# Hybrid encoder block on eight cores: heads interleaved with the scan, mix folded into the input projection, weights cast by DMA at the start

**Trace summary.** How to read it: one execution, slowest core, us unless ns; L and a number is a source line. 1 busy time by engine, 2 the same in 40 slices (tenths; PEclk the granted TensorE clock), 3 DMA queues, 4 the chain that set the end, 5 groups by cost and what they waited for, 6 DMA issues and landing times.

```text
span 2807.4 us, 42508 instructions; the slowest of 8 cores (2762.5 to 2807.4 us)
## 1 busy us (share of the span) xinstructions
PE 2089.0 (74%) x11536; PEld 1064.0 (38%) x11632; DVE 1116.9 (40%) x3017; ACT 1053.4 (38%) x2595; POOL 391.7 (14%) x558
## 2 busy tenths in 40 slices
PE   0288678687668599788792685977859769988986
PEld 0235335335325253333342353443534425433432
DVE  1336536536536412423423146263462622244243
ACT  3335525526515432212114247374473723111121
POOL 0001201201201201221211003020030200122122
PEclk9997688687769699999995797987979879999998
DMA  8244452565564204334434110010100021344343
GB/s 206 97 91 64 80 84 64 124 140 118 128 135 82 68 9 156 120 129 142 137 114 156 38 39 1 1 39 1 39 1 1 2 68 53 121 150 144 127 142 105
DMA packets 221961, 246.81 MB, mean 88 GB/s; under 512 B 117537, under 2 KB 139041, under 8 KB 221601
## 3 DMA queue, kind: packets, MB, share of 16 engines
q1 hardware_dynamic: 205090, 224.65, 29.8%
q0 software_dynamic: 4608, 16.78, 1.5%
q10 hardware_dynamic: 12032, 2.66, 0.4%
HBM read 201.54 MB, written 42.50 MB: 87 GB/s over the span
## 4 chain that ended last, share of the span: by engine, by line
PE 53%; DMA 13%; DVE 12%; issue 9%; ACT 8%; SPq 1%; DVEq 1%; POOL 1%; ACTq 1%; POOLq 0%
PE ps L346 51%; DVE arena L327 6%; ACT arena L309 5%; DMA arena<-w_in 4%; DMA wsc<-arena 4%; ACT arena L331 3%; DMA arena<-wsc 2%; PE ps L351 2%; DVE arena L333 2%; DVE arena L319 2%; DVE arena L312 2%; DMA arena<-x 1%; DVEq L158 1%; POOL arena L312 1%; DMA arena<-w_out 1%
## 5 line engine op out<-in xcount | busy, mean ns | idle before, releaser
L346 PE MATMUL ps<-arena 128*128 128x512 bf16 (+5 forms) x10768 | 2011.2, 341 | 433.2 <-DVE arena L312 132.5
L346 PEld LDWEIGHTS ps<-arena 128*128 128x128 bf16 x10864 | 1000.9, 103 | 1417.2 <-issue 695.3
L327 DVE SCALAR_TENSOR_TENSOR arena<-arena,ps 128x512 f32<-128x512 f32 (+2 forms) x960 | 485.4, 539 | 874.0 <-PE ps L346 418.9
L312 POOL TENSOR_TENSOR arena<-arena 128x128 bf16<-128x128 bf16 (+3 forms) x480 | 355.3, 752 | 2165.6 <-ACT arena L309 1197.2
L309 ACT ACTIVATE arena<-ps 128x512 f32<-128x512 f32 (+2 forms) x640 | 272.5, 426 | 759.3 <-PE ps L346 663.8
L309 ACT ACTIVATE arena<-ps,arena 128x128 bf16<-128x128 f32 (+2 forms) x640 | 280.4, 470 | 426.3 <-PE ps L346 368.4
L331 ACT CAST arena<-ps 128x512 bf16<-128x512 f32 (+1 forms) x352 | 179.2, 509 | 357.2 <-PE ps L346 308.7
L351 PE MATMUL ps<-arena 128*128 128x128 bf16 x768 | 112.4, 272 | 266.7 <-DVE arena L319 151.5
L319 DVE TENSOR_SCALAR arena<-arena 128x128 bf16<-128x128 f32 (+5 forms) x465 | 167.0, 394 | 266.2 <-DMA arena<-w_in 173.1
L309 ACT ACTIVATE arena<-arena 128x256 bf16<-128x256 bf16 (+4 forms) x462 | 217.3, 501 | 76.5 <-DVE arena L319 23.5
L327 DVE SCALAR_TENSOR_TENSOR arena<-arena 128x1 f32<-128x1 f32 (+3 forms) x540 | 184.0, 346 | 137.6 <-ACT arena L309 75.7
(11 more groups left out here) (16 smaller groups left out, 124.0 us busy)
## 6 DMA issues: line engine op xcount, KB each, us to landing
arena<-wsc SPq DMA_DIRECT2D x64, 1024.0 KB, 5.8
arena<-x SPq DMA_DIRECT2D x64, 512.0 KB, 7.1
arena<-w_in SPq DMA_DIRECT2D x160, 128.0 KB, 3.5
arena<-wsc SPq DMA_DIRECT2D x8, 2560.0 KB, 11.0
arena<-w_in SPq DMA_DIRECT2D x64, 256.0 KB, 3.7
arena<-wsc SPq DMA_DIRECT2D x64, 256.0 KB, 3.0
y<-arena POOLq DMA_DIRECT2D x32, 512.0 KB, 5.8
wsc<-arena SPq DMA_DIRECT2D x112, 128.0 KB, 2.5
```

The source lines that it names most:

```text
L312: sc.add(eng, lambda e: e.tensor_tensor(out.ap, a.ap, b.ap, op), reads=[a, b], writes=[out])
L327: sc.add(eng, lambda e: e.scalar_tensor_tensor(out.ap, a.ap, sa, bap, op0, op1), reads=r, writes=[out])
L346: ins = e.matmul(out.ap, l.ap, rh.ap, start=(i == 0), stop=(i == n - 1))
```

**Starting point.**

- device time, median of three: 2789.33 us (2786.19 to 2800.51)
- profiled execution, span of the slowest core: 2807.4 us
- TensorE busy: 2089.0 us (74%), 11536 matmuls
- VectorE busy: 1116.9 us (40%)
- ScalarE busy: 1053.4 us (38%)
- GpSimd busy: 391.7 us (14%)
- mean granted TensorE clock, cores of the two dies: 0.876 and 0.873
- chain that ended last, by engine: PE 53%, DMA 13%, DVE 12%, issue 9%, ACT 8%
- DMA traffic: 246.81 MB

**Reference program.**

```python
h = rms_norm(x, norm_pre_g)
u_a, z_a, q, k, v, o, z_b, gates, g_a, g_b = split(h @ w_in)
# A: four channel groups, centred means over windows 2/4/8/16 minus the token
pooled = multiscale_pool(u_a)
mixed = einsum('bsgc,gcd->bsgd', pooled, pool_mix_w)      # 256x256 per group
y_a = mixed * pool_scale * silu(z_a)
# B: 4 heads of 256, forward and backward scan, chunks of 128 tokens
q, k = silu(depthwise_conv5([q, k]) + bias)
#   C_t = f_t C_{t-1} + i_t k_t v_t^T;  n_t = f_t n_{t-1} + i_t k_t
#   h_t = (q_t C_t) / max(|q_t . n_t|, 1)
hb = rms_per_head(h_fwd + h_bwd) * mlstm_norm_g
y_b = hb * sigmoid(o) * silu(z_b)
merged = sigmoid(g_a + b0) * (y_a @ w_pp) + sigmoid(g_b + b1) * (y_b @ w_pm)
out = x + rms_norm(merged @ w_out, norm_post_g)
```

**Change tried.** The program is restructured. Weights come in laid out as they are used, in float32; GpSimd's queue issues one casting DMA of up to 1 MB for each piece, HBM to HBM, all of them before its other work. The pre-norm gain is multiplied into x instead of the weights. While the scan of head h runs, its steps are interleaved with values and scores of that head (computed once for both directions), the projections and convolutions of head h+1, and gates, norm and transposes of head h-1. The state's sum column travels in the same matmul as the state. The convolution's bias and SiLU are one ScalarE instruction. The mix is multiplied into the pooling projection's weights once (`fuse_unit`), and the neighbour blocks of the pooling are 8 columns wide. The next sequence's normalisation runs inside the last stage. A read of a PSUM bank by one engine now also waits for reads of it by another.

```diff
-                        pairs.append((rowb[0:1, cg * 128:(cg + 1) * 128], rowb[0:1, 2048:2560]))
-                        act(tb, pb, AF.Tanh, scale=0.5)
-                        stt("dve", dst, tb, 1.0, pb, ALU.add, ALU.mult)
...
-                        for dc in range(2):
-                            mm(psN[dr][:, dc:dc + 1], [(ks[:, dc * 128:(dc + 1) * 128], vtok[:, t, 256:257])])
...
-                    mm(psM, [(wmx[:, oh, pgp * 2 + kc, :], pooledT[:, pgp * 2 + kc, gc]) for kc in range(2)])
...
+            if k[0] == "ps":
+                for r in s.rd.get(k, ()):
+                    if r.eng != eng:
+                        s._dep(op, r)
...
+WSHAPES = {"qk": (8, 2048), "v": (4, 2048), "oz": (4, 4096), "za": (8, 1024), "p3": (8, 4096),
+           "out": (1, 8192), "gate": (1, 128), "mix": (1, 2048), "ut": (8, 1024)}
+
+
...
+        def cast_piece(name, j, a, b):
+            def go():
+                dma("pool", b_d[name][j][:, a:b], w_d[name][j][:, a:b], [], [("w", name, j, a // 2048)])
+            casts.append(go)
+        def cast_all(name, j):
+            n = WSHAPES[name][1]
+            for a in range(0, n, 2048):
+                cast_piece(name, j, a, min(n, a + 2048))
...
+        cast_all("qk", 0); cast_all("qk", 1); cast_all("gate", 0); cast_all("v", 0)
+        cast_all("qk", 2); cast_all("qk", 3); cast_all("oz", 0); cast_all("v", 1)
+        cast_all("mix", 0)
+        for r in range(8):
+            cast_all("ut", r)
+        cast_all("qk", 4); cast_all("qk", 5); cast_all("oz", 1); cast_all("v", 2)
+        cast_all("qk", 6); cast_all("qk", 7); cast_all("oz", 2); cast_all("v", 3)
+        for c in range(8):
+            cast_all("za", c)
+        cast_all("oz", 3)
+        for c in range(8):
+            cast_all("p3", c)
+        cast_all("out", 0)
+        def docast(n=1):
+            for _ in range(n):
+                if casts:
+                    casts.pop(0)()
+
+        docast(2)
+        dma("pool", masks.ap, cd[:, C_MF:C_MB + 1], [], [masks])
+        docast(2)
+        dma("pool", poolM.ap, cd[:, C_POOL:C_POOL + 12], [], [poolM])
+        dma("pool", poolE.ap, cst_d[:, C_EDGE * 128:C_EDGE * 128 + 64].rearrange("p (a b) -> p a b", b=8), [], [poolE])
+        docast(200)
...
+        def make_diag(h, kind):
+            for j_ in range(2):
+                cg = kind * 8 + h * 2 + j_
+                for j in range(5):
+                    o = P_CW + cg * 5 + j
+                    ts("pool", diag[kind][:, j_ * 5 + j], identf, par[:, o:o + 1], None, ALU.mult)
+
+        def qk_units(h, kind, bank):
+            units = []
+            dst = qT[h % 2] if kind == 0 else kT
+            def proj(j, g):
+                def go():
+                    pb = psv(bank())
+                    mm(pb, [(wqk[kind][:, j, c], xT[:, c, g * 512:(g + 1) * 512]) for c in range(8)])
+                    cp("act", qkpre[:, j, 2 + g * 512:2 + (g + 1) * 512], pb)
+                return go
+            def conv(j, g):
+                def go():
+                    cg = kind * 8 + h * 2 + j
+                    pb = psv(bank())
+                    mm(pb, [(diag[kind][:, j * 5 + k], qkpre[:, j, g * 512 + k:g * 512 + k + 512]) for k in range(5)])
+                    act(dst[:, j, g * 512:(g + 1) * 512], pb, AF.Silu, bias=parc(P_CB + cg))
+                return go
+            for j in range(2):
+                pr = [proj(j, g) for g in range(NG)]
+                cv = [conv(j, g) for g in range(NG)]
+                for g in range(NG):
+                    units.append(pr[g])
+                    if g >= 1:
+                        units.append(cv[g - 1])
+                units.append(cv[NG - 1])
+            return units
+
...
+        def prep_units(h, i):
+            t1, t2 = i, NT - 1 - i
+            def u_kt():
+                pk = psv(4, BF16)
+                for n, t in enumerate((t1, t2)):
+                    for j in range(2):
+                        tr(pk[:, n * 256 + j * 128:n * 256 + (j + 1) * 128], kT[:, j, t * 128:(t + 1) * 128], identb)
+                kk = pk[:, 0:512]
+                cp("act", ktok.two(t1, t2), kk, kk.ap.rearrange("p (a b) -> p a b", a=2))
+                for t in (t1, t2):
+                    cp("pool", vp[:, t, 0, 256:257], g_ea[:, 0, t, h:h + 1])
+                    cp("pool", vp[:, t, 1, 256:257], g_ea[:, 1, NT - 1 - t, h:h + 1])
+            def u_v(t, n):
+                def go():
+                    pb = psv(FB())[:, 0:256]
+                    mm(pb, [(xT[:, c, t * 128:(t + 1) * 128], wv[:, c, :]) for c in range(8)])
+                    sa = g_ea[:, 0, t, h:h + 1]; sb = g_ea[:, 1, NT - 1 - t, h:h + 1]
+                    if n == 0:
+                        act(vp[:, t, 0, 0:256], pb, AF.Identity, scale=sa)
+                        ts("dve", vp[:, t, 1, 0:256], pb, sb, None, ALU.mult)
+                    else:
+                        ts("dve", vp[:, t, 0, 0:256], pb, sa, None, ALU.mult)
+                        act(vp[:, t, 1, 0:256], pb, AF.Identity, scale=sb)
+                return go
+            def u_s():
+                ps_ = psv(4)[:, 0:256]
+                for n, t in enumerate((t1, t2)):
+                    tc_ = slice(t * 128, (t + 1) * 128)
+                    mm(ps_[:, n * 128:(n + 1) * 128], [(kT[:, c, tc_], qT[h % 2][:, c, tc_]) for c in range(2)])
+                for n, t in enumerate((t1, t2)):
+                    tt("dve", Sm[:, t], ps_, masks, ALU.mult,
+                       a_ap=ps_[:, n * 128:(n + 1) * 128].ap.unsqueeze(1).broadcast_to([128, 2, 128]))
+            return [u_kt, u_v(t1, 0), u_v(t2, 1), u_s]
+
...
+        def fin_units(h, i):
+            t1, t2 = i, NT - 1 - i
+            base = (fcount[0] % 2) * 2
+            fcount[0] += 1
+            def u_g(n, t):
+                def go():
+                    pb = psv(FB())
+                    mm(pb, [(xT[:, c, t * 128:(t + 1) * 128], woz[:, c, :]) for c in range(8)])
+                    act(th_[n], pb[:, 0:256], AF.Tanh, scale=0.5)
+                    act(sl_[n], pb[:, 256:512], AF.Silu)
+                    stt(a_, th_[n], 1.0, sl_[n], ALU.add, ALU.mult)
+                    stt(yb[base + n], hfirst[:, t], rsh[:, t:t + 1], a_, ALU.mult, ALU.mult)
+                return go
...
+        def scan_num(h, i):
+            tl = (i, NT - 1 - i)
+            for dr in range(2):
+                t = tl[dr]
+                pairs = [(Sm[:, t, dr], vp[:, t, dr, 0:257])]
+                if i > 0:
+                    pairs += [(qT[h % 2][:, c, t * 128:(t + 1) * 128], Cb[:, dr, c, 0:257]) for c in range(2)]
+                mm(numv[dr][:, 0:257], pairs)
+            act(V(dn2.ap.unsqueeze(2), "sb", dn2.off, [128, 2, 1], [0, 4, 4], 4), denv, AF.Abs)
+            tt("dve", ad2, dn2, g_cl[:, :, i, h], ALU.max)
+            sc.add("dve", lambda e: e.reciprocal(rd2.ap, ad2.ap), reads=[ad2], writes=[rd2])
+
+        def scan_evac(h, i):
+            tl = (i, NT - 1 - i)
+            for dr in range(2):
+                t = tl[dr]
+                src = numv[dr][:, 0:256]
+                if i < HALF:
+                    act(hfirst[:, t], src, AF.Identity, scale=rd2[:, dr:dr + 1])
                 else:
+                    stt(hfirst[:, t], src, rd2[:, dr:dr + 1], hfirst[:, t], ALU.mult, ALU.add)
+                    act(junk[dr], hfirst[:, t], AF.Square, accum=ssh[:, t:t + 1])
+
+        def scan_p(h, i, dr):
+            if i == NT - 1:
+                return
+            t = (i, NT - 1 - i)[dr]
+            for dc in range(2):
+                mm(Pv[:, dc], [(ktok[:, t, dc * 128:(dc + 1) * 128], vp[:, t, dr, 0:257])])
+            if i == 0:
+                cp("dve", Cst[:, dr], Pv)
+            else:
+                stt(Cst[:, dr], Cst[:, dr], g_dd[:, dr, h, i:i + 1], Pv, ALU.mult, ALU.add)
+            dn = g_dd[:, dr, h, i + 1:i + 2]
+            if dr == 0:
+                act(Cb[:, dr, :, 0:257], Cst[:, dr], AF.Identity, scale=dn)
+            else:
+                ts("dve", Cb[:, dr, :, 0:257], Cst[:, dr], dn, None, ALU.mult)
+
...
+        def fuse_unit(r):
+            def go():
+                u_ = utb[r % 2]
+                wload(u_, "ut", r)
                 for hf in range(2):
+                    pb = psv(FB())
+                    for q in range(2):
+                        g_ = hf * 2 + q
+                        mm(pb[:, q * 256:(q + 1) * 256], [(u_[:, g_ * 2 + kc], mix[:, g_ * 2 + kc, :]) for kc in range(2)])
+                    cp("act" if hf == 0 else "dve", wub[r % 2][:, hf * 512:(hf + 1) * 512], pb)
+                dma("sp", bu_d[r], wub[r % 2].ap, [wub[r % 2]], [("w", "u", r)])
+            return go
+
...
+        def pool_mm(pb, g, oc):
+            pgp = oc // 2
+            os_ = slice(oc * 128, (oc + 1) * 128)
+            r = [poolM, poolE]
+            seq = []
+            for tl in range(4):
+                t = g * 4 + tl
+                var = 1 if t == 0 else (2 if t == NT - 1 else 0)
```

(168 more changed lines are left out.)

858 lines of the change are left out of this document (311 added, 547 removed).

**After the run.** Run time went down by 10.1%.

The changed kernel took 2515.3 us, the median of five runs, against 2789.33 us for the kernel before. Two of the five fell into the chip's slower state (2578.95 and 2616.83 us) and are left out of the ratio, which is 0.8995, with a 95% interval from 0.8963 to 0.9027. The profiled execution's span was 2507.6 us, 299.8 us less than the 2807.4 us before.

A forecast was written before the change was run, and what follows sets the result against it. The prediction took TensorE to bound the kernel over most of its length: 1850 us busy, 350 us idle kept and 200 us at the beginning sum to 2400 us, with a range from 2230 to 2590 us.

The forecast's parts named there:

- about 40 of 106.7 us: In scores and pooling: half the 128-column score products and most of the neighbour blocks' width, about 40 of 107 us.
- 164 us from removed work: TensorE over the whole kernel: fewer matmuls, less some 10 us for folded weights, take busy time from 2089 to about 1925 us.
- 75 us from the clock: TensorE: denser work lifts the granted clock from 0.89 and 0.91 towards full speed, busy time from about 1925 to 1850 us.
- I allowed 350 us: TensorE idle time kept for seams, the half of each scan with little filling, and the last stage: 350 us.
- 200 us without convolutions: At the beginning: GpSimd's 58 casts delay the first diagonals 175 to 265 us, taken as 200 us.
- The way to slower: Finish inside the scans: two table loads per tile add 330 us; with casts at half rate about 2850 us; slower: chance 0.05.

**Why the prediction was right in direction and inside its range.**

**The main cause is the interleaving.** One head's scan runs inside the projections and finishing work of its neighbours. With the same operations in stages again the kernel took 3210.4 us instead of 2515.3 us, so the whole gain and 421 us more depend on it. It pays twice: in the profile 493 us of waiting were hidden, and the same 10614 matmuls were busy 203 us less, at a mean granted clock of 0.944 against 0.83. I estimate that some 160 of these 203 us are the clock: counting every product by its columns, one a cycle (512 columns took 218 ns at 0.99), products worth 241 us at the full clock started at 0.50 without the interleaving, and 78 us with it. The rest is probably that a product that stands alone does not overlap its neighbours. A scan step with nothing between its parts took 5.5 us at a granted clock of 0.50 (1.2 GHz); in a filled first half of a head TensorE was busy 62.91 of 64 us at 1.00 (2.4 GHz). The 695 us are the price of taking the filling from the new scan, not the gain over the old kernel, whose scan was pipelined in another way: that step took 2.9 to 4.1 us, and over eight scans the new chain alone is 287 us longer than the old one. Against the kernel before, the two profiles show 252 us less busy time, 149 us less idle time outside the beginning and 102 us more in it. So the run shows that the gain needs the interleaving; how much of the 274 us it makes over the old scan is not shown.

**The strongest rival was fewer matmuls; it is worth 53 us of 274.** With bias rows, second scores, one-column sums and the mix's products put back, the kernel took 2568.7 us. Their busy time was 102.9 us, so about half lay in waits. The prediction took busy time off the sum in full and kept the idle time apart, and that step counts too much: a product removed from a stretch that waits turns into waiting. The narrow pooling blocks were not among what was put back. For them and the halved scores the forecast of about 40 of 106.7 us of busy time holds: the pooling's 736 products took 37.1 us against 46.6 us, and the scores 24.7 us against about 60 us.

**Less work on ScalarE is not the cause by itself.** With 512 scaling instructions back in the scans, ScalarE was busy 1032.8 us instead of 844.0 us and the kernel took 2525.2 us, 10 us more by the medians and 20 us by the ratios. Once the steps are filled, ScalarE has slack. In the old scan it had little, 2 of 24 us: moving only the output gates into it, with two PSUM banks taken from the numerators, gave 2857.2 us, 2.8% slower than before. In the second sequence the heads took as long as before (523 against 526 us from the first scan to the fourth), as the longer scans ate what the tile loops gave, and the first sequence lost time beside its casts (658 against 630 us). How much of that is ScalarE and how much the banks was not separated.

**Busy time.** I forecast about 1850 us of TensorE with a higher clock; the profile has 1836.9 us, at 0.944 instead of 0.872. The number was right, and the split nearly so. I had 164 us from removed work and 75 us from the clock. By the same estimate the clock gave about 100 us (products worth 180 us at the full clock started at 0.50 in the kernel before, 78 us after), which leaves about 150 us for removed work and closer packing.

**Idle time outside the beginning.** I allowed 350 us and the profile has 459 us (671 less 212 in the first 228 us). This term was the largest miss, 109 of the 115 us between forecast and measurement: the mechanism was right, and this size was off. Of it 149 and 137 us lie in the heads, 42 us in the last stage of sequence 2 and 130 us in that of sequence 1. In the heads the second half of a scan has less to fill it (46.41 us busy of 63), the last head has no next one to project (38 us idle of 141 in sequence 2), and the projections before the first scan and the finish after the last have no scan beside them (18 us idle each). Into the last stage of sequence 1 the next sequence's normalisation was put without a stage of lead: its transposes come right behind the VectorE operations that feed them. TensorE's longest waits between 904 and 1440 us of the changed kernel say so; the second line is waits for the merge weights:

```profile
PE ps L408 <- DVE arena L383: 77.2, 15, 17.3
PE ps L403 <- DMA arena<-b_p: 37.6, 5, 14.2
```

Still, that stage took 531 us where the last stage and the separate normalisation had taken 543 + 58 us.

**The beginning.** I forecast 200 us without convolutions from 35 MB that must land before GpSimd is free. It was free at 200.9 us, as the semaphore chain said, and the first convolutions could have had their diagonals at 214.5 us. But what TensorE waited for first was x: it stood still for 113 us, one stretch, because loads of x lay behind the casts in DMA engines that were 99% busy, and took up to 118.2 us to land. Both ended within 15 us of each other, so that the forecast of this stage came out near for a reason that it did not name. The Trainium skill's page "DMA: Bandwidth & Descriptors", section "Issuing engines are not separate DMA queues", states that transfers issued by the scalar, sync and gpsimd engines run on the same 16 engines and interleave; the landing times of x, 118.2 us under the casts and 6.5 us in the median, agree. With only head 0's four casts at the beginning and the rest paced through the first heads, the first projection started at 125.8 us instead of 228.4 us and the kernel took 2422.9 us: issuing all at once had cost 92 us. Pacing brings x and GpSimd's diagonals forward together, so the run doesn't part the two.

Moving the casts off VectorE and ScalarE gained about as much in the heads as it cost at the beginning. Before, the heads of sequence 1 took 124 us longer than those of sequence 2 (836 and 712 us), and after 23 us longer (676 and 653 us), while the beginning is 97 us longer. This is read from the two traces; no run did that part alone.

**The way to slower did not come.** I had priced a table load for each Tanh and each Silu in 128 tiles, 330 us on ScalarE. The alternating Tanh and Silu needed no table loads: the profile has five in all, at 1283 ns. The Trainium skill's page "ScalarE: Activation LUTs", section "What ACT_TABLE_LOAD costs", gives the same 1283 ns and says that a switch to a different set costs it, plus a drain; the five loads beside 128 alternating pairs show that the pair needs no switch here.

**The sum.** 1837 us busy, 212 us idle at the beginning and 459 us idle elsewhere make 2508 us, where I had 1850, 200 and 350. In all I had forecast a gain of 389 us, and it was 274 us; the range held the rest. What stays open is a clean price of the interleaving against the old scan: the new scan's algebra (values scaled for both directions, the sum column in the state product) and the interleaving come together, and only taking the second away was tried. The added waits of one engine's reads of a PSUM bank for another's were not priced either.

**What to carry to other kernels.**

A recurrence that is bound by its own chain is worth filling with another head's independent products, and the gain is both the waits and the clock; but look first whether the steps have room on the other engines and in PSUM for what the filling brings. Bulk transfers that nobody needs for hundreds of microseconds should be paced behind the few that are needed now, since they share the DMA engines with them. Before counting a removed instruction as time saved, look whether the stretch it leaves is busy or waiting: here about half of the busy time that was put back cost nothing. And busy times of two forms of product that alternate must not be added, since they overlap.

**What was not expected of the hardware.**

- A scan with 2.5 us of products in a 5.5 us step ran at a granted clock of 0.50, while the same products between others ran at 1.00. The 1216 products of 257 columns took 297.7 us alone and 198.9 us filled.
- Under HBM-to-HBM casting DMAs the 16 DMA engines were 98 to 101% busy at 116 to 152 GB/s in the profile's count, and a 512 KB load took up to 118.2 us beside them. That count holds only what a cast writes: a piece that reads 1 MB is listed with 512 KB. In the first 228 us GpSimd's queue carried 20.44 MB, nearly all of it casts, which so read some 40 MB: an estimated 175 GB/s of reading, beside 51 GB/s of other transfers. So the two counts can't be compared as they stand, and the casts were not shown to be slower than the 197 GB/s, at a share of 0.88, of the first 50 us of the kernel before.
- Narrow products are cheap, though a sum by forms hides it. In the trace of the change, 12 pooling products (4 of 128 columns, 8 of 8) took 0.57 us, and the next product started 0.42 us after the first of them; before, 22 of 128 columns took 1.39 us, both at a granted clock of 1.00:

```profile
2171.09 0.57 PE L821 MATMUL ps<-arena 128*128 128x128 bf16 x12
2171.51 1.89 PE L403 MATMUL ps<-arena 128*128 128x512 bf16 x8
...
2339.71 1.39 PE L346 MATMUL ps<-arena 128*128 128x128 bf16 x22 [0.21 <-ACT arena L331]
```
